# Odd layer of a two-layer decoder trunk: later group root, earlier conformer taps, and an earlier reciprocal in the last row

## The edit

Four parts. The conformer's accumulators for channel tiles 2 and 3 take their banks, and get their first tap, at chunks 8 and 14 instead of 10 and 20; two VectorE taps move from step 25 of the input projection to step 21. On GpSimd the addition of square 1 goes ahead of the rows of pair 6. For group 0, ScalarE's `root(0)` goes behind the four conformer gates, VectorE's `rstd(0)` from pair 6 to pair 7, TensorE's `square_roots(0)` from ahead of `out1` to between its k = 0 and k = 1; the conversion `mix_hi(4, 8)` goes behind `root(1)` and a weight split, and VectorE's weight split ahead of `rms(0)`. In the last row of the last LayerNorm the reciprocal of the deviation goes ahead of the first multiplication.

```diff
-ROWS_BY_POOL = {2: 2, 4: 7, 6: 9}
-SQUARES_ADDED = {1: 10, 2: 11, 3: 12, 5: 13, 6: 14}
+ROWS_BY_POOL = {2: 2, 4: 7, 6: 10}
+SQUARES_ADDED = {1: 8, 2: 11, 3: 12, 5: 13, 6: 14}
...
-        INSERTED = {2: [("cacc", 1)], 5: [("cacc", 1)], 10: [("cacc", 1)],
-                    12: [("free cacc", 0)], 15: [("free cacc", 1), ("stok", 2)], 18: [("slast", 1)],
-                    20: [("cacc", 1), ("sxt", 2)], 21: [("free cacc", 2), ("sxt", 2)], 22: [("sxt", 2)], 23: [("sxt", 2)],
+        INSERTED = {2: [("cacc", 1)], 5: [("cacc", 1)], 8: [("cacc", 1)], 14: [("cacc", 1)],
+                    12: [("free cacc", 0)], 15: [("stok", 2)], 16: [("free cacc", 1)], 18: [("slast", 1)],
+                    20: [("sxt", 2)], 21: [("free cacc", 2), ("sxt", 2)], 22: [("sxt", 2)], 23: [("sxt", 2)],
...
-        TILES += [("rbc0", 1), ("out1", 4), ("free rsum", 0), ("rbc1", 1), ("free rsum", 1), ("turn", 5), ("out1", 4)]
+        TILES += [("out1", 4), ("rbc0", 1), ("free rsum", 0), ("rbc1", 1), ("free rsum", 1), ("turn", 4), ("out1", 4)]
...
             rows(4)
+            add_squares(1)
             rows(6)
-            add_squares(1)
...
                     if hp == 5:
                         square_sums(0)
-                square_roots(0)
...
-                            between={2: lambda: square_sums(1), 6: lambda: square_roots(1)} if l else {3: even_back},
+                            between={1: lambda: square_roots(0), 2: lambda: square_sums(1), 6: lambda: square_roots(1)} if l else {3: even_back},
...
-                if i in (3, 5, 10, 20):
-                    conf_first((3, 5, 10, 20).index(i))
+                if i in (3, 5, 8, 14):
+                    conf_first((3, 5, 8, 14).index(i))
...
                 if hp == 5:
-                    root(0)
                     conf_gate(0)
                     conf_gate(1)
                 if hp == 6:
                     conf_gate(2)
                     conf_gate(3)
-            mix_hi(4, 8)
+                    root(0)
             root(1)
             split(FIRST["out1"] + 1 + W_SLOTS)
+            mix_hi(4, 8)
             mix_hi(8, 12)
...
+                    dve.wait_ge(S("ln_std"), NT * n + t + 1)
+                    step(dve.reciprocal(scale, scale))
                     for half, part in enumerate(parts):
                         step(stt(row[:, part], row[:, part], mean, bank("gain", half)[:], SUB, MUL))
-                        if half == 0:
-                            dve.wait_ge(S("ln_std"), NT * n + t + 1)
-                            step(dve.reciprocal(scale, scale))
                         done(stt(row[:, part], row[:, part], scale, bank("gain", 2 + half)[:], MUL, ADD), "out_rows")
...
-                return at[i] if i < 13 else min(32 + 2 * (i - 12), 3 * DVE_TAPS) if i < 22 else min(3 * DVE_TAPS + 4 * (i - 21), 4 * DVE_TAPS)
+                return at[i] if i < 13 else min(32 + 2 * (i - 12), 50) if i < 22 else min(50 + 4 * (i - 21), 4 * DVE_TAPS)
...
-                if hp == 6:
+                if hp == 7:
                     rstd(0)
                 if hp >= 6:
                     conf_lo(2 * hp - 12)
                     conf_lo(2 * hp - 11)
+            split(FIRST["out1"] + 1 + W_SLOTS)
             rms(0)
             mix_lo(4, 8)
             rstd(1)
-            split(FIRST["out1"] + 1 + W_SLOTS)
             rms(1)
```

## What the kernel has to compute

```python
def _conformer_conv(c, conv_w, conv_b, ln_g, ln_b):
    c = c.astype(jnp.float32)
    val, gate = jnp.split(c, 2, axis=-1)
    u = _causal_dwconv(val * jax.nn.sigmoid(gate), conv_w, conv_b)     # 31 taps, 512 channels
    return jax.nn.silu(_layer_norm(u, ln_g, ln_b))

def _mamba2_ssd(z, xbc, dt_raw, conv_w, conv_b, dt_bias, a_log, d_skip, norm_g):
    ...
    y = y.reshape(bsz, seqlen, SSM_INNER) * jax.nn.silu(z.astype(f32))
    yg = y.reshape(bsz, seqlen, G, SSM_INNER // G)                     # G = 2 groups of 512
    yg = yg * lax.rsqrt(jnp.mean(jnp.square(yg), axis=-1, keepdims=True) + LN_EPS)
    return yg.reshape(bsz, seqlen, SSM_INNER) * norm_g

def reference(x, mem, ...):
    h = x
    for i in range(DEPTH):                                             # layer 0 even, layer 1 odd
        ...
        else:
            p = h @ od_w_in[j]
            ...
            mix = jnp.concatenate([y_c, y_d], axis=-1).astype(h.dtype) @ od_w_out[j]
        h = _layer_norm(DN_ALPHA * h + mix, ln_mix_g[i], ln_mix_b[i])
        h = _layer_norm(DN_ALPHA * h + _mem_cross_attn(h, mem, xa_wq[i], xa_wk[i], xa_wv[i], xa_wo[i]),
                        ln_mem_g[i], ln_mem_b[i])
        ffn = jnp.square(jax.nn.relu(h @ ffn_w1[i])) @ ffn_w2[i]
        h = _layer_norm(DN_ALPHA * h + ffn, ln_ffn_g[i], ln_ffn_b[i])
    return h
```

## Where the time went without the edit

| what | before |
|---|---|
| median of three runs | 1645.45 us (1645.14 to 1646.39) |
| profiled execution, its own time / span | 1646.39 us / 1644.7 us |
| TensorE matmuls (PE) | 1608.1 us busy, 98% |
| VectorE (DVE) | 999.1 us, 61% |
| ScalarE (ACT) | 736.8 us, 45% |
| GpSimd (POOL) | 200.9 us, 12% |
| PE busy from 900 to 950 us (input projection of the odd layer) | 44.40 us; DVE busy 48.32 us |
| PE busy from 1041 to 1056 us (start of out1) | 13.15 us |
| PE busy from 1628 to 1646 us (tail) | 6.28 us; DVE busy 12.82 us |

### One profiled run, no edit

One profiled execution on the slowest core, in us unless ns is written; L12 is line 12 of the kernel. 1 busy time (PEld: TensorE's weight loads), 2 busy tenths in 40 slices (PEclk: granted clock), 3 DMA queues, 4 the chain that ended last, 5 costly groups with the idle time before them and its releaser, 6 DMA issues.

```text
span 1644.7 us, 24576 instructions
## 1 busy us (share of the span) xinstructions
PE 1608.1 (98%) x9898; PEld 1338.5 (81%) x9898; DVE 999.1 (61%) x1236; ACT 736.8 (45%) x983; POOL 200.9 (12%) x189
## 2 busy tenths in 40 slices
PE   9999999999999999999999999999999999999997
PEld 8787887988878888888787777789888788888886
DVE  4679757755676434434598976757556764433445
ACT  4545644555263232324368856535452623323232
POOL 6111201002000000000036833100020000000001
PEclk9999999999999999999999999999999999999999
DMA  6221004441223232333242220244412223323231
GB/s 211 82 72 65 16 4 155 142 152 64 71 97 103 90 102 90 103 91 127 79 140 77 91 89 14 103 164 142 143 52 102 79 90 103 103 90 103 90 128 64
DMA packets 41297, 159.60 MB, mean 97 GB/s; under 512 B 4576, under 2 KB 4704, under 8 KB 39776
## 3 DMA queue, kind: packets, MB, share of 16 engines
q1 hardware_dynamic: 40896, 155.93, 29.2%
q10 hardware_dynamic: 288, 2.10, 0.3%
HBM read 153.81 MB, written 4.19 MB: 96 GB/s over the span
## 4 chain that ended last, share of the span: by engine, by line
PE 86%; DVE 9%; ACT 3%; issue 2%; POOL 0%; DVEq 0%; ACTq 0%; POOLq 0%
PE bank L668 41%; PE bank L742 34%; DVE sconv L1954 1%; PE bank L902 1%; PE bank L887 1%; DVE mix L1951 1%; DVE bank L1954 1%; DVE h L1954 1%; PE bank L1257 1%; PE bank L981 0%; PE bank L1347 0%; DVE mts L1951 0%; PE bank L652 0%; DVE lnst L2285 0%; PE bank L917 0%
## 5 line engine op out<-in xcount | busy, mean ns | idle before, releaser
L1938 DVE TENSOR_TENSOR w_lo<-w_raw,w_hi 128x1024 fp32r<-128x1024 f32 x263 | 331.3, 1261 | 277.7 <-ACT w_hi L1401 274.4
L1401 ACT ACTIVATE w_hi<-w_raw 128x1024 fp32r<-128x1024 f32 x263 | 278.8, 1061 | 343.7 <-PE bank L742 328.9
L668 PE MATMUL bank<-act_hi,w_hi 128*128 128x512 f32 x1048 | 413.1, 395 | 7.4 <-DVE sconv L1954 5.3
L668 PE MATMUL bank<-act_lo,w_hi 128*128 128x512 f32 x1048 | 408.1, 391 | 0.4
L668 PE MATMUL bank<-act_hi,w_lo 128*128 128x512 f32 x1048 | 265.5, 389 | 0.1
L668 PEld LDWEIGHTS bank<-act_hi,w_hi 128*128 128x128 f32 x1048 | 197.5, 189 | 53.2 <-DVE sconv L1954 5.8
L668 PEld LDWEIGHTS bank<-act_lo,w_hi 128*128 128x128 f32 x1048 | 197.7, 189 | 43.9 <-DVE act_lo L1951 2.1
L668 PEld LDWEIGHTS bank<-act_hi,w_lo 128*128 128x128 f32 x1048 | 196.5, 188 | 41.5 <-DVE w_lo L1938 1.1
L742 PE MATMUL bank<-w_hi,aux_hi 128*128 128x512 f32 x576 | 224.4, 390 | 0.0
L742 PE MATMUL bank<-w_hi,aux_lo 128*128 128x512 f32 x576 | 224.1, 389 | 0.0
L742 PE MATMUL bank<-w_lo,aux_hi 128*128 128x512 f32 x576 | 151.7, 389 | 0.0
(11 more groups left out here) (335 smaller groups left out, 1953.2 us busy)
## 6 DMA issues: line engine op xcount, KB each, us to landing
w_raw<-weights SPq DMA_DIRECT2D x263, 512.0 KB, 3.5
gb<-ln_rows SPq DMA_DIRECT2D x6, 1024.0 KB, 6.3
stage<-x_feat SPq DMA_DIRECT2D x4, 512.0 KB, 5.9
h<-x_tok SPq DMA_DIRECT2D x1, 2048.0 KB, 7.5
stage<-mem_feat ACTq DMA_DIRECT2D x2, 1024.0 KB, 7.4
spill<-h SPq DMA_DIRECT2D x1, 2048.0 KB, 6.9
h<-spill SPq DMA_DIRECT2D x1, 2048.0 KB, 9.0
out<-h SPq DMA_DIRECT2D x3, 512.0 KB, 2.7
```

Source lines behind the costliest of these rows:

```text
L668: return pe.matmul(banks[i][:, 0:n], w[:, s, k * P:k * P + P], x[:, k, 0:n], start=first, stop=last)
L1401: act.activation(w_hi[:, s], w_raw[:, s], ACT.Copy).then_inc(S("w_hi_done"), 1)
L1938: dve.tensor_tensor(w_lo[:, s], w_raw[:, s], f(w_hi[:, s]), ALU.subtract).then_inc(S("w_split"), 1)
```

## A guess before measuring

TensorE, busy for 98% of the span, was taken as the bound, so only its gaps count: 1645.45 + 5 + 0.4 = 1650.9 us. With half clock possible (1652.9, one in three), it predicted 1651.2 us, range 1647.3 to 1653.8.

## On the chip

New time over old: 1.0052, so slower.

The changed kernel took 1654.50 us (median; 1653.88 to 1656.02) against 1645.43 us before: 9.1 us more. The ratio to the kernel before is 1.0052, 95% interval 1.0040 to 1.0064. The forecast was slower, at 1651.2 us with a range up to 1653.8; the time lies above that range.

A forecast was written before the change was run, and what follows sets the result against it.

The forecast's parts named there:

- The gap and the wait behind it: Start of the odd layer's output projection: TensorE meets the reciprocal's broadcast near 1047.7 and waits about 4.3 us; k=4 comes late.
- The second wait: Output projection, ahead of k=4: VectorE's split, four normalising passes and subtraction let k=4 begin near 1065.3 instead of 1060.34.
- the sum: Whole kernel: 1645.45 + 5 (output projection) + 0.4 (tail) = 1650.9 us, without the half clock.
- the clock: TensorE behind the new gap: matmuls may run at half clock, costing 2 us, to 1652.9; chance one in three.
- the start of the output projection: Odd layer: projection begins 1.65 us earlier, but the late root's broadcast and k=4 wait; loss about 5 us.
- The input projection: Gap of 4.51 us ahead of the chunk at 948.00 stays, as moved taps come later; zero, give or take one.
- The tail: Last LayerNorm row: hoisted reciprocal puts the wait for ScalarE's root ahead of the first multiply; 0.4 us later.
- The strongest way to the other side: Earlier accumulator and conformer gate remove part of the 4.51 us gap and its clock loss, root wait shorter: 1641.5 us; faster 7%.

## Review

### Why the prediction was right in its direction and too low in its size

**What decided the outcome.** The change puts the square root of group 0 on ScalarE behind all four conformer gates, and its broadcast on TensorE one step into the output projection. TensorE works in program order, so it stood 4.08 us at the broadcast, with 1.3 us more ahead of k = 4, and ran at half rate behind the gap. With this part alone in the kernel before, it took 1652.77 us against 1645.87; with this part alone taken back, 1646.55. With the broadcast moved behind k = 1 and the square sums, and the root as late as ever, it took 1648.92 instead of the changed kernel's 1654.50, and the gap was gone. With the root ahead of two of the four gates instead, the wait shrank from 4.08 to 1.38 us. The main cause is thus the place of the broadcast in TensorE's list relative to the moment at which the root is ready.

**The gap and the wait behind it: right.** The prediction placed the broadcast's wait at 4.3 us; it was 4.08. It had the root ready 1.28 + 0.27 us behind the last gate; the rows are 1050.80 and 1052.09. The Trainium skill, "ScalarE: Activation LUTs", section "What ACT_TABLE_LOAD costs", gives 1283 ns for the load and another 1380 ns of drain for each switch. The load agrees (1.28 us); no drain of that length shows here: the load began at 1050.80, 0.02 us behind the end of the gate before it at 1050.78, and the root began at 1052.09, 0.01 us behind the load. Where a row has the duration, the row is used. The second wait, ahead of k = 4, was foreseen as well: 1.5 us by the sum, 1.26 measured, with the chain as told: VectorE's chunk split (1.22 us), four normalising passes (3.09 us) and one subtraction.

**The step that failed: the clock was held at one in three and left out of the sum.** The prediction gave 5 us for the start of the output projection, and 2 us more only if the gap took the clock down, a case that it held at one in three. The clock did go down, in the traces of the changed kernel and of the kernel with the late root alone: in the changed kernel's the granted clock was 0.50 from 1052 to 1058 us. From the last pair's products to k = 4 the changed kernel needs 25.76 us against 17.98, 7.78 more. By rows: `out1` begins 1.57 us sooner after them (3.59 against 5.16), the gap is 4.08, the broadcast takes 1.73 to the next matmul (0.81 at full rate, as group 1's did in the kernel before), k = 0 and k = 1 take 1.91 more, the low products 0.21, and the stretch up to k = 4 is 1.42 longer. Of these, 0.92 + 1.69 + 0.21 = 2.8 us are the half rate (k = 1 took 3.56 instead of 1.87). Without them the stretch loses 5.0 us, the prediction's figure, so the waiting was sized rightly and the clock was the term that failed. With the gap filled by matmuls that compute nothing, k = 4 came 2.66 us sooner behind the first product of the output projection, and the kernel took 1651.68 us, 5.8 above its own runs of before instead of 9.1. The evidence was in the rows of the kernel before: a gap of 4.51 us in the input projection was followed by matmuls of 0.63 us. A gap of 4.3 us deserved to be taken as the same case, and the sum would have been 1652.9, inside the range; the rest up to 1654.5 is in the half rate at the MLP and in GpSimd's order, told below, which the sum did not have.

The Trainium skill, "TensorE: Matmul & The Clock Gate", section "Wait — 56ns, not 53.3ns?", gives 426.7 ns from start to start for 512 columns at 1.2 GHz and 215.7 ns at 2.4 GHz. The trace is near both: 0.43 us between starts (1055.42 to 1055.85) behind the gap, 0.23 elsewhere.

**The part that was not in the sum: half rate far from the change.** At the start of the odd layer's MLP, some 240 us behind, the changed kernel ran some matmuls at 0.63 us behind a wait of 1.23 us that the kernel before has too, without that result. It made 1.16 us. The same 1.16 to 1.17 us were there with the late root alone and with the broadcast moved behind k = 1, and absent in the other five traces. With the gap filled, the half rate came behind the 1.64 us wait for GpSimd at pair 6 instead, where the other five traces with this wait have none. What decides whether such a short wait is followed by half rate was not found. It is not the kernel alone: with the broadcast moved, ten executions took 1647.06 to 1651.99 us, the slowest two at a mean granted clock of 0.993, the others at 0.994 to 0.996.

**GpSimd's order: overlooked.** The prediction did not price it. The changed kernel loses 0.56 us there. The addition of the square of pair 1 waits for ScalarE, and the rows of pair 6 that now stand behind it come 1.63 us late for TensorE. Alone in the kernel before, this reordering costs 0.55 us between the first and the last pair, though the one execution of it, at 1644.59 us, was no slower than the kernel before, as its pairs began 2.4 us earlier. Most of the rest is given back by the wait of 0.89 us behind it in the kernel before, which is gone.

**The input projection: right.** The gap of 4.5 us there was forecast to stay, since the moved taps come behind the convolution that releases the bank; it is 4.97 us now, and 4.96 as well with GpSimd's part alone, where no tap was moved, so the change did not make it longer. The stage ends at the same time (1017.31 against 1017.29), but this moves by up to 3 us between executions; the stronger sign is that the change without the late root took only 0.7 us more than before.

**The tail: wrong.** Hoisting the last row's reciprocal was to cost 0.4 us. VectorE's last instruction does come 0.5 us later, but the span ends 11.4 to 11.5 us behind the last matmul group in all eight traces, with the hoist or without it. The last path is thus not VectorE's chain alone: the store of the row before is issued at 1649.78, 1.8 us ahead of the last result, and 4.4 us remain from there to the end of the span. That the queued stores set the end is an inference; it was not isolated.

The strongest way to the other side, 1641.5 us with the input projection's gap shortened, did not come about in any run.

### What to carry to other kernels

When a result is made late on one engine, look for the instruction in the in-order list of the engine that sets the time which waits for it, and place that instruction behind work that needs nothing from it: moving one broadcast over k = 1 and the square sums gave back 6.5 us by k = 4, and 5.6 us in the median, without making the root any earlier. Price a new gap on TensorE as the gap plus what follows it: if the kernel's own trace shows a gap of like length with half-rate matmuls behind it, put that cost into the sum and not into the margin. A step that removes a table load can still lose, if it delays the one result that the busiest engine meets first.

### What the runs showed of the hardware that was not expected

- A wait of 2.53 us of TensorE was followed by matmuls of 0.63 us, where one of 1.26 us in the same place was not; in another place, waits of 1.23 us were followed by them in three traces and not in five, and waits of 1.64 us for GpSimd in one trace and not in five.
- Filling a gap with 16 useless 128x128 matmuls held the granted clock at 1.00 from 1045 to 1065 us and shortened the kernel from 1654.50 to 1651.68 us, though they compute nothing that is used.
- VectorE's last result 0.5 us later left the distance from the last matmul group to the end of the span at 11.4 to 11.5 us.
